# Hybrid decoder layer on eight cores: three late own-token chunks in place of four, and new orders of loads, ScalarE, GpSimd and gate work

**Profiler page.** How to read it: one execution, slowest core, us unless ns; L and a number is a source line. 1 busy time by engine, 2 the same in 40 slices (tenths; PEclk the granted TensorE clock), 3 DMA queues, 4 the chain that set the end, 5 groups by cost and what they waited for, 6 DMA issues and landing times.

```text
span 627.0 us, 11086 instructions; the slowest of 8 cores (614.8 to 627.0 us)
## 1 busy us (share of the span) xinstructions
PE 585.8 (93%) x4387; PEld 525.4 (84%) x4387; DVE 438.2 (70%) x684; ACT 293.8 (47%) x626; POOL 176.1 (28%) x118
## 2 busy tenths in 40 slices
PE   3698999999999999999999996988999899999997
PEld 2597899999999999999999995975777678888643
DVE  3922459988986799988999999605647767754510
ACT  6636544666866751123322431157556465573600
POOL 1872209533432222222334334100205411111000
PEclk9999999999999999999999997999999989997999
DMA  7955019556758555893552179784887525581950
GB/s 185 304 130 146 7 52 296 192 131 189 256 127 281 148 156 120 206 247 114 147 147 72 47 243 246 200 226 157 200 180 159 110 52 112 106 276 39 318 214 33
DMA packets 153862, 103.03 MB, mean 164 GB/s; under 512 B 62308, under 2 KB 142396, under 8 KB 153740
## 3 DMA queue, kind: packets, MB, share of 16 engines
q1 hardware_dynamic: 136548, 82.04, 50.3%
q10 hardware_dynamic: 17264, 20.29, 9.4%
HBM read 80.04 MB, written 22.00 MB: 163 GB/s over the span
## 4 chain that ended last, share of the span: by engine, by line
PE 78%; issue 5%; DMA 5%; ACT 5%; POOL 3%; DVE 2%; SPq 1%; ACTq 0%; DVEq 0%; POOLq 0%
PE bank L98 15%; PE bank L100 14%; PE bank L99 14%; PE bank L107 12%; PE bank L1986 4%; PE bank L729 3%; DMA own_raw<-in_w_in 3%; PE bank L1473 2%; PE bank L1480 2%; PE bank L1560 2%; DMA xt<-in_x_hist 2%; POOL branch_space L1338 2%; PE bank L715 1%; PE bank L1545 1%; PE bank L1460 1%
## 5 line engine op out<-in xcount | busy, mean ns | idle before, releaser
L98 PE MATMUL bank<-h_high,w_high 128*128 128x352 f32 (+3 forms) x600 | 196.7, 328 | 0.0
L100 PE MATMUL bank<-h_high,w_low 128*128 128x352 f32 (+3 forms) x600 | 193.0, 322 | 0.0
L99 PE MATMUL bank<-h_low,w_high 128*128 128x352 f32 (+3 forms) x600 | 192.8, 321 | 0.0
L98 PEld LDWEIGHTS bank<-h_high,w_high 128*128 128x128 f32 (+1 forms) x600 | 112.6, 188 | 1.5 <-ACT early_free L784 1.0
L99 PEld LDWEIGHTS bank<-h_low,w_high 128*128 128x128 f32 (+1 forms) x600 | 112.7, 188 | 0.5
L100 PEld LDWEIGHTS bank<-h_high,w_low 128*128 128x128 f32 (+1 forms) x600 | 112.4, 187 | 0.2
L945 DVE SCALAR_TENSOR_TENSOR early_free<-early_free,cw 128x1040 f32<-128x1040 f32 x48 | 87.4, 1820 | 11.1 <-ACT early_free L822 10.0
L784 ACT ACTIVATE early_free<-bank 128x352 f32<-128x352 f32 (+3 forms) x77 | 32.5, 450 | 113.0 <-PE bank L100 98.7
L622 POOL CAST w_high<-w_raw 128x1024 fp32r<-128x1024 f32 x24 | 26.6, 1110 | 175.9 <-PE bank L100 170.1
L107 PE MATMUL bank<-own_raw,h_own 128*128 128x256 f32 x256 | 60.2, 390 | 6.8 <-DMA own_raw<-in_w_in 5.1
L624 POOL TENSOR_TENSOR w_low<-w_raw,w_high 128x1024 fp32r<-128x1024 f32 x24 | 62.1, 2589 | 2.0
(11 more groups left out here) (233 smaller groups left out, 939.8 us busy)
## 6 DMA issues: line engine op xcount, KB each, us to landing
own_raw<-in_w_in SPq DMA_DIRECT2D x22, 1024.0 KB, 12.0
w_raw<-in_w_in SPq DMA_DIRECT2D x24, 512.0 KB, 9.8
y_dram<-early_free ACTq DMA_DIRECT2D x16, 576.0 KB, 4.4
early_free<-grow_dram SPq DMA_DIRECT2D x8, 576.0 KB, 6.9
U_dram<-early_free ACTq DMA_DIRECT2D x8, 576.0 KB, 4.5
branch_space<-y_dram SPq DMA_DIRECT2D x9, 512.0 KB, 5.6
branch_space<-y_dram SPq DMA_DIRECT2D x36, 128.0 KB, 5.2
xt<-in_x_hist SPq DMA_DIRECT2D x8, 512.0 KB, 7.9
```

The lines of the kernel that those rows point to most:

```text
L98: nc.tensor.matmul(out, w_high, x_high, start=(k == 0), stop=False)
L99: nc.tensor.matmul(out, w_high, x_low, start=False, stop=False)
L100: last = nc.tensor.matmul(out, w_low, x_high, start=False, stop=(k == len(ws) - 1))
```

**Old kernel.**

| what | value |
|---|---|
| median of 3 runs | 631.97 us (631.88 to 633.22) |
| the profiled execution | 628.93 us |
| span of its slowest core (core 1) | 627.0 us, others from 614.8 |
| TensorE busy | 585.8 us (93%) |
| VectorE, ScalarE, GpSimd busy | 438.2, 293.8, 176.1 us |
| granted TensorE clock, mean | 0.981 on core 1 |

**Task.**

```python
def hybrid_layer(x, rel_bias, norm_w, w_in, ...):
    h = rms_norm(x, norm_w)
    p = h @ w_in                                   # 1040 tokens (16 meta) x 1024 features
    (qa, ka, va, za, qi, ki, wi, qb, kb, vb, zb, bb, ab, ga, gb) = split_columns(p)
    # sparse attention: top 256 keys by an indexer score, QK-norm, T5 bias, 8 heads of 64
    ya = sparse_attention(qa, ka, va, qi, ki, wi, rel_bias, q_norm_w, k_norm_w)
    ya = (ya * silu(za)) @ w_proj_a
    # gated delta rule, 8 heads of 128, after a causal convolution of 4 taps
    qg, kg, vg = split(causal_depthwise_conv_silu(concat([qb, kb, vb]), conv_w), 3)
    o_b = gated_delta_rule(l2_norm(qg), l2_norm(kg), vg, g, beta)
    yb = (rms_norm(o_b, gdn_norm_w) * silu(zb)) @ w_proj_b
    m = sigmoid(ga) * ya + sigmoid(gb) * yb
    return x + m @ w_out
```

**Modification.**

`LATE_OWN` goes from 4 to 3: the first 256 columns of `gb` are projected in the first stage (stored with a plain copy), and 19 chunks instead of 18 lie there. On SyncE the second loads come one slot later, after the own loads of that slot, and the first loads two slots later. The own queries' SiLU and square run in the first stage, on ScalarE just before its last copy, with the square in `raw_q`; the query norm and the scaling of the own queries come later in the list. The order of the key norms on GpSimd and of the gate's transpose against the last mixing products changes as well.

```diff
-LATE_OWN = 4
+LATE_OWN = 3
...
-            if n == plan.slots - 4:
+            if n == plan.slots - 3:
                 loads.second(sp)
-            if n == plan.slots - 3:
                 loads.new(sp)
...
                     sp.dma_start(lanes[:, b], src).then_inc(lanes_loaded, 16)
+            if n == H + KA + 2:
                 loads.first(sp)
...
-                func = ACT.Silu if what in ("za", "zb") else ACT.Sigmoid
+                func = {"ga": ACT.Sigmoid, "gb": ACT.Copy}.get(what, ACT.Silu)
...
+        def gate_queries():
+            act.wait_ge(qb_conved, CONV)
+            nc.scalar.activation(yq[:], yq[:], ACT.Silu).then_inc(yq_step, 1)
+            act.wait_ge(yq_step, 1)
+            nc.scalar.activation(raw_q[:, :, 0:P], yq[:], ACT.Square).then_inc(yq_step, 1)
...
         for key in fills[EARLY_FILLS:]:
             what = key[0]
+            if key == fills[-1]:
+                gate_queries()
...
-    head = [[("gate_queries",), ("q_norm",)], [("own", 0)], both("qs", True, "own") + [("own_queries",)]] + [[("vtr", 0, g)] for g in range(3)] + [[("turn_x", 0), ("own", 1)]]
-    head += [[("row",), ("vtr", 1, 0)], [("vtr", 1, 1)], [("ksq", 0), ("vtr", 1, 2)], [("qT",), ("own", 2), ("ksq", 1)]]
+    head = [[("q_square",)], [("own", 0)], both("qs", True, "own") + [("q_norm",)]] + [[("vtr", 0, g)] for g in range(3)] + [[("turn_x", 0), ("own", 1)]]
+    head += [[("own_queries",), ("row",), ("vtr", 1, 0)], [("vtr", 1, 1)], [("ksq", 0), ("vtr", 1, 2)], [("qT",), ("own", 2), ("ksq", 1)]]
...
-    head += [[("ksum", 2, 0), ("ksum", 2, 1)], [("ksum", 2, 2), ("own", 3)]] + [[("ksum", 3, s)] for s in S]
-    head += [[("kexp", f), ("band", f)] + ([("knorm", f - 1)] if f else []) for f in range(KA)]
+    head += [[("ksum", 2, 0), ("ksum", 2, 1)], [("ksum", 2, 2)]] + [[("ksum", 3, s)] for s in S]
+    head += [[("kexp", f), ("knorm", f), ("band", f)] for f in range(KA)]
...
-            head += [[("knorm", KA - 1)]] if p == 1 else []
...
-    head += [[("gate",), ("gturn",)], [("mix", PAIRS - 1, 0)], [("mix", PAIRS - 1, 1)], [("gated",)]]
+    head += [[("gate",), ("mix", PAIRS - 1, 0)], [("mix", PAIRS - 1, 1)], [("gturn",)], [("gated",)]]
...
-    q_square = band[:, 4:8].rearrange("p a (b i) -> p (a b) i", i=P)
+    q_square = raw_q[:, :, 0:P]
...
         load_key(3)
-        load_late(3)
         load_tile_keys(2)
...
         def new_values(t, g):
             act.wait_ge(vn_made, step_no(t, g))
+            if t == 0 and g == 0:
+                act.wait_ge(q_normed_own, 1)
```

More of the change, by code:

```diff
@@ L395, in __init__ @@
         self.y = [sem(f"y_saved{i}") for i in range(plan.Y)]
-        self.x, self.inverse, self.step, self.qb_conved = (sem(n) for n in ("x_saved", "inverse_ready", "step", "qb_conved"))
+        self.x, self.inverse, self.step, self.qb_conved, self.yq_step = (
+            sem(n) for n in ("x_saved", "inverse_ready", "step", "qb_conved", "yq_step"))
         self.filled, self.read_act, self.read_dve = (sem(n) for n in ("filled", "read_act", "read_dve"))
@@ L530, in projections @@
         sem(n) for n in ("decay_act", "decay_dve", "scored", "solved", "lanes_ready"))
-    step, qb_conved, first_tap = saves.step, saves.qb_conved, sem("first_tap")
+    step, qb_conved, yq_step, first_tap = saves.step, saves.qb_conved, saves.yq_step, sem("first_tap")
     picked_out, summed, logged, u_weighed = (sem(n) for n in ("picked_out", "summed", "logged", "u_weighed"))
@@ L1108, with branches @@
 JOBS_BY_DVE = ("row", "vtr", "qT", "Y5", "Z", "ZT", "at", "logit", "band", "ya")
-def branches(nc, keep, place, tables, banks, saves, consts, decay, own_decay, yq, hidden, qa, gdn_norm_w, rel_bias, table, q_norm_w, k_norm_w, dram, gT, oT, last_w, weights, h_own):
+def branches(nc, keep, place, tables, banks, saves, consts, decay, own_decay, yq, hidden, qa, gdn_norm_w, rel_bias, table, q_norm_w, k_norm_w, dram, gT, oT, last_w, weights, h_own, raw_q):
     whole, neg_here, to_end, norm_k, inv_k, out_weight = decay
@@ L1156, in branches @@
         "x_turned", "ks_made", "rhs_made", "vn_made", "v_new", "skv_made", "s_kept"))
-    yq_step, wq_ready, o_made, o_kept, o_step, o_summed, o_scaled = (sem(n) for n in (
-        "yq_step", "wq_ready", "o_made", "o_kept", "o_step", "o_summed", "o_scaled"))
+    yq_step = saves.yq_step
+    wq_ready, o_made, o_kept, o_step, o_summed, o_scaled = (sem(n) for n in (
+        "wq_ready", "o_made", "o_kept", "o_step", "o_summed", "o_scaled"))
     aq_step, aq_added, q_scaled, k_squared, k_ready, k_normed, negated, exped, mixed_up, mixed_step = (
@@ L1361, in sum_queries @@
             pe.wait_ge(yq_step, 2)
-            nc.tensor.matmul(out[:], ones, q_square[:, 4 * g:4 * g + 4].rearrange("p h i -> p (h i)"),
+            nc.tensor.matmul(out[:].rearrange("p (h i) -> p h i", i=P), ones, q_square[:, 4 * g:4 * g + 4],
                              start=True, stop=True).then_inc(filled, 1)
@@ L1588, in own_queries @@
             dve.wait_ge(yq_step, 3)
-            nc.vector.tensor_tensor(yq[:], yq[:], q_square[:], ALU.mult).then_inc(q_normed_own, 1)
+            nc.vector.tensor_tensor(yq[:], yq[:], q_square, ALU.mult).then_inc(q_normed_own, 1)
         def turn_x(t):
@@ L1675, in bias_row, with q_square_sums @@
             nc.vector.tensor_copy(row_sb[:], bank_of(("row",))[0:H, 0:NBIAS]).then_inc(read_dve, 1)
+        def q_square_sums():
+            dve.wait_ge(aq_step, 1)
+            nc.vector.tensor_reduce(aq_total[:], aq_square.rearrange("p (h d) -> p h d", d=DH), AX.X, ALU.add).then_inc(aq_added, 1)
         def q_norm():
             per_head = lambda ap: ap.rearrange("p (h d) -> p h d", d=DH)
-            dve.wait_ge(aq_step, 1)
-            nc.vector.tensor_reduce(aq_total[:], per_head(aq_square), AX.X, ALU.add).then_inc(aq_added, 1)
             dve.wait_ge(nw_loaded, 64)
@@ L1752, in on_vector @@
         walk({"ya": gate_a, "own_queries": own_queries, "turn_x": turn_x, "vt": values, "at": own_decays, "KS": right_sides,
-              "SKV": keep_state, "outputs": outputs, "out_norm": out_norm, "row": bias_row, "vtr": keep_values, "q_norm": q_norm,
+              "SKV": keep_state, "outputs": outputs, "out_norm": out_norm, "row": bias_row, "vtr": keep_values, "q_square": q_square_sums, "q_norm": q_norm,
               "qT": keep_queries, "band": keep_band, "logit": masked_max, "gate": weigh_gate,
@@ L1767, in keep_own @@
             act.dma_start(dram[what][:, 2 * P * n:2 * P * n + 2 * P], band[:, i]).then_inc(saves.stage[slot], 16)
[L1769 to L1774, removed]
         def log_queries(_, g):
             wait_filled(act, ("qs", _, g))
-            nc.scalar.activation(q_square[:, 4 * g:4 * g + 4].rearrange("p h i -> p (h i)"), bank_of(("qs", _, g))[:], ACT.Ln,
+            if g == 0:
+                act.wait_ge(made, 2)
+            nc.scalar.activation(q_square[:, 4 * g:4 * g + 4], bank_of(("qs", _, g))[:].rearrange("p (h i) -> p h i", i=P), ACT.Ln,
                                  bias=eps[:, 0:1]).then_inc(read_act, 1)
@@ L1782, in own_queries @@
             read(act, ("qs", "own", 1))
-            nc.scalar.activation(q_square[:], q_square[:], ACT.Exp, scale=-0.5, bias=eps[:, 1:2]).then_inc(yq_step, 1)
+            nc.scalar.activation(q_square, q_square, ACT.Exp, scale=-0.5, bias=eps[:, 1:2]).then_inc(yq_step, 1)
         def keys(t, g):
@@ L1833, in keep_outputs, with q_square_sums @@
                                  scale=gw[:, 0:1]).then_inc(read_act, 1)
+        def q_square_sums():
+            nc.scalar.activation(aq_square, qa[:], ACT.Square).then_inc(aq_step, 1)
         def q_norm():
-            nc.scalar.activation(aq_square, qa[:], ACT.Square).then_inc(aq_step, 1)
             act.wait_ge(aq_added, 1)
@@ L1886, in keep_gate @@
             nc.scalar.activation(gateT[:].rearrange("p f i -> p (f i)"), bank_of(("gturn",))[:], ACT.Copy).then_inc(read_act, 1)
-        walk({"own": keep_own, "gate_queries": gate_queries, "qs": log_queries, "own_queries": own_queries, "kt": keys, "VN": new_values, "Y6": keep_y6, "W6": keep_w6,
-              "QS": weigh_queries, "out_norm": out_norm, "oT": keep_outputs, "q_norm": q_norm,
+        walk({"own": keep_own, "qs": log_queries, "own_queries": own_queries, "kt": keys, "VN": new_values, "Y6": keep_y6, "W6": keep_w6,
+              "QS": weigh_queries, "out_norm": out_norm, "oT": keep_outputs, "q_square": q_square_sums, "q_norm": q_norm,
               "ksq": square_keys, "ksum": log_keys, "kexp": root_keys, "exp": exp, "turnp": keep_probs,
@@ L2074, in hybrid_layer @@
             nc, keep, place, project_space.work[:].rearrange("p n t h -> p (n t h)"), turned, saves, consts, decay, own_decay, yq, score, qa, gdn_norm_w, rel_bias, band_tab, q_norm_w,
-            k_norm_w, dram, place["gT"], place["oT"], last_w, weights, h_own)
+            k_norm_w, dram, place["gT"], place["oT"], last_w, weights, h_own, raw_q)
```

**Effect.** New time over old: 0.9728, so faster.

| what | before | after |
|---|---|---|
| median, lowest to highest | 631.92 us (628.28 to 633.22) | 614.0 us (613.09 to 615.64) |
| ratio, 95% interval | | 0.9728 (0.9683 to 0.9774) |
| the profiled execution | 628.93 us | 613.09 us |
| spans of the cores | 614.8 to 627.0 us | 606.0 to 611.1 us |

The change made the kernel 17.9 us faster by the medians, 15.8 us in the two profiled executions. The forecast was 9 us, to 623 us, with a range from 618 to 628 us. In some executions of any of these kernels cores of one die or of both hold a lower granted clock in the first stage (0.79 to 0.81 between 50 and 200 us where it was read) and take longer; the ratios leave such executions out, and the last two experiments, in which most were of that kind, are read by their stretches in the late stage.

The account below looks back on a forecast made before the run. It took TensorE to bound the kernel, busy 585.8 of 627.0 us, with only idle time to win. 5.1 + 4.1 - 2 + 1.5 = 8.7 us, plus about 0.5 for the clock, minus some: 9 us, or 623 us, between 618 and 628.

Parts of the forecast that it names:

- Queries: Turn to the late stage: TensorE's 2.4 and 1.7 us waits for ScalarE's query work should go, 4.1 us won.
- give-back: Late stage, third own chunk: its weights are requested only once the first chunk is computed, losing about 2 us.
- Own loads: Fourth own load, issued ahead of TensorE's wait for it: the 5.1 us go (3.0 to 5.1 us over cores).
- The work cancels: One chunk's 16 matmuls, about 3.5 us, leave the late stage and enter the projections, for no net change.
- Gate: End of attention: gate's transpose waits 2.3 us for VectorE; two blocks of mixing ahead of it win 1.5 us.
- Clock: Around the removed TensorE gaps: a clock that sags less, worth about 0.5 us.

Follow-up runs that it names:

- the last two experiments: Kernel before with only GpSimd's order changed, an empty place kept in the job list: median 641.71 us; changed kernel with query work put back: median 638.04 us.

**Why the prediction was wrong.**

The prediction named the right side but gave 9 us where 17.9 us (medians) and 15.8 us (profiled executions) were measured. The main cause of the measured outcome is that TensorE lost its waits at three places in the late stage, and at two of them also the slow matmuls that came with the wait. Together the three are worth 14.6 us on the mean of the cores, whose span fell by 14.7 us. The largest, 6.5 us from the order of GpSimd's work, the prediction had not priced at all.

- **Left out: the order of the key norms on GpSimd.** This is the step that failed. The prediction did not follow the reordered key norms to an engine that waited for them, and put them at nothing. In the kernel before, the fourth norm stood behind a scaling of values that could not start until 493.57 us, though the norm's own input was ready at 481.9 us; VectorE stood 3.9 us for the norm, TensorE 1.6 and 1.1 us for VectorE, and the clock was at its lower level from 500.5 to 507.3 us. With GpSimd's order changed and every other engine's order kept, the stretch between the third and the fourth state update of the delta rule fell from 21.6 to 15.7 us and the one ahead of it from 15.4 to 14.8: 6.5 us. Busy shares hid this: GpSimd is busy 28% of the span. The Trainium skill, "PSUM — Partial Sum Buffer", section "Engine vs sequencer instructions", says that the queues of ScalarE, VectorE and GpSimd are strict FIFO; GpSimd's 6.39 us of idling ahead of the scaling, with the norm's input ready, agrees.

- **Queries, under-sized.** The prediction took away the 2.4 and 1.7 us that TensorE waited for ScalarE at the turn to the late stage, and gave 2 us back for the weights of the third own chunk: 2.1 us net. With the query work put back into the changed kernel, the time from the first transposed keys to the second own chunk was 13.2 us instead of 7.4: 5.7 us. ScalarE's chain set that time, and a core at full clock shows a third wait for it, 1.2 us, which slow matmuls covered on the core that was read. The give-back did not come either: the third chunk follows the second by 8.6 us, before by 8.4. The prediction took about 12 us for its load, the median of all such loads in the kernel before. At this place the load took 6.6 to 8.2 us from issue to landing before and 8.9 to 10.5 us after, and on the slowest core it was asked for 11.5 us ahead of its use.

- **Own loads, over-sized.** The 5.1 us wait for own weights went, and with the second loads put behind the own loads alone the late stage started 7.6 us sooner on the slowest core (wait and slow matmuls) and 5.2 us on the mean. But the prediction let that gain run through to the end. Between the first and second state update TensorE meets the blocks of the inverse, loads that SyncE issues and that it waited for on six cores instead of two; that stretch took 28.0 us instead of 25.8. The mean span fell by 2.4 us and the slowest core's by 3.8 us, not 5.1. By its ratio, 0.9898, that kernel was 1% faster than the kernel before.

- **"The work cancels": wrong by about 2 us.** The prediction said that an own chunk costs the same in either stage. With four late chunks put back into the changed kernel it took 610.5 us instead of 614.0; on the mean of the cores the projections ended 3.7 us sooner and the late stage took only 2.0 us more. In the late stage part of the chunk lay under a wait for a DMA. So the step that the change is named for is a loss by itself.

- **Gate, about right in mechanism.** Predicted 1.5 us, measured 2.4: with the gate's transpose put back ahead of the last two mixing products the changed kernel took 616.5 us, and the stretch between updates 7 and 8 took 16.4 us instead of 14.0. On five cores the clock fell behind the wait and they lost 3.0 us, on three it did not and they lost 1.4.

- **Clock, under-sized.** The prediction gave the clock 0.5 us. TensorE's busy time fell by 6.4 us on the slowest core with the same number of matmuls; this is contained in the parts above and does not add to them. The trace before had it: a mean granted clock of 0.981 on that core, and windows with 0.51, 0.57 and 0.53 at the waits. After, the mean is 0.994.

On the mean of the cores the parts are -2.4 (own loads), +1.7 (own chunk), -5.7 (queries), -6.5 (GpSimd), -2.4 (gate), and about +0.4 for the list of jobs, which became one place shorter. They give -14.9 us, where the mean span fell by 14.7. The agreement is closer than the parts are known: the first two rest on the stretch between updates 1 and 2, which differed by 1.3 us between executions with the same order of TensorE's work in it. That the slowest core gained 15.9 us, more than the mean, fits its longer wait for own weights before: 5.1 us, where the mean of the cores was 3.5. The remaining 2 us between profiled executions and medians were not traced; the profiled execution before was itself 3 us under its median.

**What to carry to other kernels.**

Follow each reordered instruction to whoever waits for it, also on an engine that is idle most of the time: with in-order engines the question is what stands ahead of it that cannot start yet. Price a TensorE wait as the wait plus the slow matmuls behind it, read from the granted clock of the window that follows, and read it on several cores, as slow matmuls can cover a wait. Before calling work that moves between stages neutral, look for waits which it covers where it is now.

**What the runs showed of the hardware.**

- A wait of under 2 us was followed by a half-clock stretch on some cores and not on others. With the gate's transpose put back, TensorE waited 1.8 us at the same place on all eight cores of one execution; five of them had a stretch of 3.4 us at 1.2 GHz behind it and three had none, and it cost the five 1.6 us more.
- The time between the first two state updates, which holds the wait for small loads from DRAM, varied from 24.1 to 28.2 us over the cores of one execution of the kernel before. The stretches between updates 2 and 3, 4 and 5, and 5 and 7 agreed within 0.1 us over all cores; those from 3 to 4 and from 7 to 8, in which the clock fell on some cores for longer than on others, varied by 0.8 and 3.2 us.
